# Gather products of the next block laid in pieces between the up products of the running block

**Profile.** How to read it: one execution, slowest core, us unless ns; L and a number is a source line. 1 busy time by engine, 2 the same in 40 slices (tenths; PEclk the granted TensorE clock), 3 DMA queues, 4 the chain that set the end, 5 groups by cost and what they waited for, 6 DMA issues and landing times.

```text
span 2184.3 us, 27627 instructions
## 1 busy us (share of the span) xinstructions
PE 2051.4 (94%) x11216; PEld 1641.4 (75%) x11216; DVE 1310.5 (60%) x1929; ACT 957.2 (44%) x1524; POOL 110.5 (5%) x116
## 2 busy tenths in 40 slices
PE   6999999997999988999999989999898999989997
PEld 2468767765888666887999977888886888857886
DVE  3354832246888666555787785554786554847554
ACT  2224331014888355443454445444454444454442
POOL 1000000000000020000010112000020000020000
PEclk8999999998999989999999999999999999989999
DMA  8142443533899424454543333545433545414451
GB/s 345 58 154 87 159 178 134 205 121 140 318 346 345 160 97 154 176 190 158 189 174 131 140 117 135 185 182 182 165 136 135 188 178 190 157 68 171 176 192 58
DMA packets 48895, 370.06 MB, mean 169 GB/s; under 512 B 5579, under 2 KB 5750, under 8 KB 9921
## 3 DMA queue, kind: packets, MB, share of 16 engines
q1 hardware_dynamic: 43632, 349.20, 43.5%
q0 software_dynamic: 4848, 18.64, 2.6%
q10 hardware_dynamic: 288, 0.47, 0.1%
HBM read 367.23 MB, written 1.05 MB: 169 GB/s over the span
## 4 chain that ended last, share of the span: by engine, by line
PE 85%; DVE 9%; ACT 4%; issue 1%; DMA 1%; POOL 0%; SPq 0%; ACTq 0%; DVEq 0%
PE pg L477 53%; PE pd L477 26%; PE pm L477 3%; DVE low L1860 1%; DVE small L2170 1%; DVE rs L2206 1%; PE pm L1061 1%; DVE rs L2205 1%; DMA ring<-in_wstream 1%; DVE rs L2166 1%; PE pm L1201 1%; DVE ar L1964 1%; ACT high L1334 1%; ACT ar L1746 1%; DVE xs L2215 1%
## 5 line engine op out<-in xcount | busy, mean ns | idle before, releaser
L1860 DVE TENSOR_TENSOR low<-ring,high 128x1024 fp32r<-128x1024 f32 x536 | 644.8, 1230 | 296.8 <-ACT high L1334 295.8
L1334 ACT CAST high<-ring 128x1024 fp32r<-128x1024 f32 x536 | 547.7, 1049 | 302.6 <-PE pd L477 120.2
L477 PE MATMUL pg<-high,xs 128*128 128x512 f32 (+1 forms) x1984 | 574.4, 368 | 21.8 <-DVE xs L2215 13.2
L477 PEld LDWEIGHTS pg<-high,xs 128*128 128x128 f32 x1984 | 361.3, 192 | 87.5 <-issue 20.0
L477 PE MATMUL pg<-low,xs 128*128 128x512 f32 (+1 forms) x992 | 362.9, 366 | 0.0
L477 PE MATMUL pd<-high,hid 128*128 128x512 f32 x864 | 282.4, 396 | 5.6 <-DVE hid L2336 5.6
L477 PE MATMUL pg<-xs,high 128*128 128x256 f32 x1344 | 242.2, 283 | 0.0
L477 PEld LDWEIGHTS pg<-low,xs 128*128 128x128 f32 x992 | 190.4, 192 | 29.7
L477 PEld LDWEIGHTS pg<-xs,high 128*128 128x128 f32 x1344 | 206.2, 188 | 5.3 <-issue 5.3
L477 PE MATMUL pg<-rh,ring 128*128 128x256 f32 (+1 forms) x832 | 205.4, 406 | 0.0
L477 PEld LDWEIGHTS pd<-high,hid 128*128 128x128 f32 x864 | 162.5, 188 | 45.1 <-DVE hid L2336 6.6
(11 more groups left out here) (365 smaller groups left out, 2183.6 us busy)
## 6 DMA issues: line engine op xcount, KB each, us to landing
ring<-in_wstream SPq DMA_DIRECT2D x208, 1024.0 KB, 4.8
ring<-in_wstream SPq DMA_DIRECT2D x31, 2048.0 KB, 7.7
ring<-in_experts SPq DMA_DIRECT2D x60, 1024.0 KB, 4.9
gb<-in_long_rows POOLq DMA_DIRECT2D x21, 512.0 KB, 4.5
hdec<-in_hy_decay POOLq DMA_DIRECT2D x4, 512.0 KB, 6.7
rh<-in_xt SPq DMA_DIRECT2D x1, 1024.0 KB, 11.7
rh<-in_ctx SPq DMA_DIRECT2D x1, 1024.0 KB, 20.1
cx<-in_cx_tables POOLq DMA_DIRECT2D x1, 1024.0 KB, 5.0
```

What stands on the lines that cost most here:

```text
L477: ins = nc.tensor.matmul(dst, lhs, rhs, start=start, stop=stop, skip_group_check=skip)
L1334: nc.scalar.copy(high[:, (s - split0) % NHIGH, :], ring[:, s % NRAW, :]).then_inc(S("high_done"), 1)
L1860: V.tensor_tensor(low[:, s % NRAW, :], ring[:, s % NRAW, :], high[:, (s - split0) % NHIGH, :].bitcast(F32), ALU.subtract).then_inc(S("low_ ...
```

**Starting point.**

| what | value |
|---|---|
| median of 3 runs | 2178.09 us |
| profiled execution, its own time | 2186.12 us |
| span of the profiled execution | 2184.3 us, 27627 instructions |
| TensorE (PE) busy | 2051.4 us, 94% of the span |
| VectorE (DVE) busy | 1310.5 us, 60% |
| ScalarE (ACT) busy | 957.2 us, 44% |
| chain of work that ended last | PE 85%, DVE 9%, ACT 4%, issue 1%, DMA 1% |
| granted TensorE clock, mean | 0.968 of full speed |

**Reference program.**

```python
def hier_moe(h, lp):
    """Two-level routing: top-1 expert group, then top-2 experts inside it; SwiGLU experts."""
    ...
    p_top, g_sel = lax.top_k(jax.nn.softmax(g_logits, axis=-1), 1)
    ...
    e_top, e_sel = lax.top_k(e_in_group, MOE_TOPK)
    w_sel = p_top * jax.nn.softmax(e_top, axis=-1)
    ...
    hg = jnp.einsum("nd,edh->neh", t, lp["moe_w_gate"])
    hu = jnp.einsum("nd,edh->neh", t, lp["moe_w_up"])
    a = jax.nn.silu(hg) * hu * combine[..., None].astype(t.dtype)
    return jnp.einsum("neh,ehd->nd", a, lp["moe_w_down"]).reshape(B, L, D)
```

**Modification.** The gather of block `b+1` is cut in eight pieces of two products; a piece stands before the up products of each of the eight `k` of the third step. ScalarE takes the first half of the gathered block before that step's silu, and the second half after it; it does the split of unit `UP[u] + 9` ahead of both. VectorE makes the low halves after that step's product with the shares (`block_raw`) instead of before it. The gather of block 0 keeps its place and order.

```diff
@@ -946,24 +946,24 @@
                     last = mm(pm[0][:, T + t * P:T + (t + 1) * P], sort[:, t:t + 1].to_broadcast([P, P]), ident, True, True)
                 last.then_inc(S("sorting"), 1)
 
-            def gather_block(b):
-
-                pe.wait_ge(S("sorted"), SORTED["slots_hot" if b else "first_hot"])
-                if b == 1:
-                    pe.wait_ge(S("sorted"), SORTED["shares_out"])
-                elif b:
-                    pe.wait_ge(S("y_out"), 2 * b - 2)
-                for h in range(2):
-                    for j in range(4):
-                        kk = 4 * h + j
-                        for t in range(TT):
-                            last = mm(pd[:, 2 * (b % 2) + h, j * P:(j + 1) * P], xh[:, t, kk * P:(kk + 1) * P],
-                                      slot_hot[:, t, b, :], t == 0, t == 1)
+            def gather_part(b, kk):
+
+                if kk == 0:
+                    pe.wait_ge(S("sorted"), SORTED["slots_hot" if b else "first_hot"])
+                    if b == 1:
+                        pe.wait_ge(S("sorted"), SORTED["shares_out"])
+                    elif b:
+                        pe.wait_ge(S("y_out"), 2 * b - 2)
+                h, j = kk // 4, kk % 4
+                for t in range(TT):
+                    last = mm(pd[:, 2 * (b % 2) + h, j * P:(j + 1) * P], xh[:, t, kk * P:(kk + 1) * P],
+                              slot_hot[:, t, b, :], t == 0, t == 1)
+                if j == 3:
                     last.then_inc(S("gathered"), 1)
 
             def up_block(u, parts):
 
-                b, _ = block_of(u)
+                b, j = block_of(u)
                 for i in parts:
                     if i == 0 and u >= 2:
                         pe.wait_ge(S("h_raw"), 2 * (u - 1))
@@ -971,6 +971,8 @@
                         pe.wait_ge(S("xb_ready"), 2 * b + i // 2 + 1)
                     w = weights(UP[u] + i)
                     for k in (2 * i, 2 * i + 1):
+                        if j == 2 and b < BLOCKS - 1:
+                            gather_part(b + 1, k)
                         for l, r in ((0, 0), (0, 1), (1, 0)):
                             c = (k % 2) * 512
                             last = mm(pg[u % 2][:, :], xb[:, b % 2, l, k, :], w[r][:, c:c + 512],
@@ -1014,7 +1016,8 @@
 
                 logit_columns()
                 rank_tokens()
-                gather_block(0)
+                for kk in range(KT):
+                    gather_part(0, kk)
                 for u in range(STEPS):
                     b, j = block_of(u)
                     up_block(u, (0,))
@@ -1023,8 +1026,6 @@
                     up_block(u, (1,))
                     if u == 0:
                         slot_shares()
-                    if b < BLOCKS - 1 and j == 2:
-                        gather_block(b + 1)
                     if u == 6:
                         slot_rows()
                     up_block(u, (2, 3))
@@ -1643,9 +1644,9 @@
                 nc.scalar.copy(hid[:, u % 2, 0, :, 0:P], pm[u % 2][:, 0:T].rearrange("p (i t) -> p i t", t=P)
                                ).then_inc(S("hid_high"), 1)
 
-            def take_block(b):
-
-                for h in range(2):
+            def take_block(b, halves=(0, 1)):
+
+                for h in halves:
                     act.wait_ge(S("gathered"), 2 * b + h + 1)
                     if b:
                         act.wait_ge(S("xb_ready"), 2 * (b - 1) + h + 1)
@@ -1673,10 +1674,12 @@
                     split_to(UP[u] + 9)
                     if b and j == 1:
                         take_output(b - 1)
+                    split_to(UP[u] + 10)
                     if b < BLOCKS - 1 and j == 2:
-                        take_block(b + 1)
-                    split_to(UP[u] + 10)
+                        take_block(b + 1, (0,))
                     block_silu(u)
+                    if b < BLOCKS - 1 and j == 2:
+                        take_block(b + 1, (1,))
                 block_high(STEPS - 1)
                 split_to(DOWN[STEPS - 1] + 5)
                 take_output(BLOCKS - 1)
@@ -2390,10 +2393,10 @@
                     split_to(UP[u] + 9)
                     if u == 6:
                         find_tokens()
+                    split_to(UP[u] + 10)
+                    block_raw(u)
                     if b < BLOCKS - 1 and j == 2:
                         lower_block(b + 1)
-                    split_to(UP[u] + 10)
-                    block_raw(u)
                 block_low(STEPS - 1)
                 split_to(DOWN[STEPS - 1] + 5)
 
```

**Predicted.** TensorE was taken to set the pace where the change acts, with ScalarE and VectorE off the path. The terms summed to zero within a few tenths of a microsecond, giving 2178.0 us, between 2174.0 and 2184.0 us.

**Effect.** New time over old: 1.0026, so close to no change.

The changed kernel takes 2188.34 us, the median of 20 runs (2182.18 to 2191.24); beside it the kernel before takes 2180.99 us, also of 20 runs (2175.10 to 2191.57). The ratio is 1.0026 with a 95% interval of 1.0016 to 1.0036: slower by about 5.7 us, clear of zero; the two medians themselves lie 7.35 us apart. The kernel before, at 2180.99 us over 20 runs, is 2.90 us above the median of its first three runs. The two traces must not be compared by their spans, because each shows one execution: that of the kernel before took 2186.12 us, over its median, and that of the changed kernel 2182.18 us, the fastest of its 20.

What follows compares the result with a forecast made beforehand.

Steps and rivals of the forecast that it cites:

- no change as the likeliest case: Whole kernel: time within 0.3% of before, chance 0.86; faster by over 0.3%, 0.07; slower by over 0.3%, 0.07.
- a sum of zero: Whole kernel: the change's effects add up to zero, give or take a few tenths of a microsecond.
- That pieces cost what one run does: Gather on TensorE: eight pieces of four instructions between up products should still cost 3.57 us, like one run.
- the 28 breaks: Up products on TensorE: seven added breaks in each of four blocks, together worth 0.3 us either way.
- That ScalarE's and VectorE's order is off the path: Third step: 2.12 us ahead of the next splits on ScalarE fits into 4.7 us before the down product's load.
- late splits in all four blocks: TensorE in four blocks: 2.12 us each, 8.5 us in all, ending at 2186.6 us; slower by over 0.3%: 0.07.

**Why the prediction was wrong.**

The prediction was 2178.0 us, in a range of 2174 to 2184 us, with no change as the likeliest case; the kernel came out at 2188.34 us against 2180.99 us, ratio 1.0026 [1.0016, 1.0036]. Of the 10.3 us between 2178.0 and 2188.34 us, 2.9 us are the kernel before itself, whose first three runs had a lower median than the 20; the rest, 7.35 us between the medians or some 5.7 us by the ratio, is the change. By the ratio the change stays within the 0.3% that the prediction held likeliest, but it is a loss clear of zero where a sum of zero was forecast.

**Main cause.** The change lets TensorE leave the expert steps 0.37 us later, and the untouched code behind them then meets a lower granted clock: from the start of the scatter to the end of the first layer's 56 products it takes 107.99 us instead of 102.27 us, 5.72 us more, at clocks of 0.83 instead of 1.00 and 0.57 instead of 0.76 in two 20 us windows. The 56 products alone took 20.55 us instead of 16.50 us. The kernel before with nothing added but 0.45 us of repeated products took 107.96 us there, at 0.83 and 0.57, and its time rose by a ratio of 1.0015 [1.0002, 1.0028]; a second trace of the change has 107.99 us, and a second one of the kernel before 102.26 us.

**That pieces cost what one run does: right within a few tenths.** The prediction took 0.11 us an instruction from the two-instruction turns and the long run, and gave 0.3 us either way for the 28 breaks added to the up products. A piece of four took 0.45 us, the steps grew from 175.62 to 175.99 us, 0.37 us or 0.09 us a block: a little over the 0.3 us, and within the few tenths that its sum allowed.

**That ScalarE's and VectorE's order is off the path: right in the changed kernel, for too large a slack.** The prediction measured the delay from the second half of the gathered block, now taken after the silu, 2.12 us, against weights that a down product needs 4.7 us later. It named the wrong load there: by the kernel's order of units, the first split behind that half is that of the second unit of the down weights, read six products after that load, so that this slack was larger still. The nearer reader was another: the low part of the hidden values ended at 563.68 us for a load at 563.77 us, 0.09 us of slack. With the new order but the gather in one run, TensorE did wait for it, four times, and the steps grew by 3.08 us. With the pieces but the old order it waited four times for the product with the shares, and the steps grew by 1.07 us, some 0.7 us of it from these waits. So each half of the change alone puts these engines on the path, and both together don't. The rival that the prediction named, late splits in all four blocks at 8.5 us, did not happen in the changed kernel: its end near 2186.6 us was close, its mechanism was not.

**The step that failed: that a sum of zero in the steps is a sum of zero for the program.** The prediction counted only where the code changed and assumed that the rest takes as long whenever it begins. The page of the kernel before showed the mean granted clock at 0.968, so some 70 us' worth of full clock (an estimate, 0.032 x 2184) were missing elsewhere in the program. Where the low stretches fall moved with the exit from the steps: the 56 products behind it took 16.50 us after the old exit and 20.55 us after one 0.37 us later. The range, read off three runs that spread over 6.5 us, took their spread for noise and left no room for a change in that.

**How firm this is.** That a delay of 0.37 to 0.45 us lengthens the 108 us behind the steps by 5.7 us rests on five traces: two of the kernel before (102.27 and 102.26 us), two of the change and one with the piece made twice (107.99, 107.99 and 107.96 us). The loss does not simply grow with the delay: traces whose steps were longer by 2.31 us (the change with one piece made five times) and by 3.08 us (the new order alone) took 103.19 and 102.34 us there. Nor is it known whether the delay alone decides: the pieces alone (1.07 us longer, 105.71 us) and the kernel before with one piece made five times (1.99 us longer, 107.86 us) had entered the steps on a clock of 0.66 from 530 to 540 us, ahead of every edit, where the other seven traces had 1.00. Which way is the common one for each kernel is not known.

That this stretch makes the loss of the whole kernel is argued from size: 0.37 + 5.72 = 6.1 us against 5.7 us by the ratio. What comes behind is open. From the end of the 56 products to the end of the span, the two traces of the kernel before take 1365.5 and 1363.2 us and the two of the change 1357.4 and 1366.3 us, so later stages move by up to 9 us either way, and whether they give back a part on average cannot be read from two traces each. The runs meant to show that a longer delay is cheaper (1.0001 [0.9985, 1.0017] and 1.0011 [0.9990, 1.0032]) were too scattered to prove it by time alone. Why the granted clock follows the exit in this way was not tried.

**What to carry to other kernels.**

Where the mean granted clock is below 1, a shift of a few tenths of a microsecond can cost over ten times itself in the stages behind it (here 0.37 us cost 5.72 us), with no instruction of those stages changed: lay the two chains against each other at fixed places behind the change, and read the clock of each window before explaining a difference by the code. Read it ahead of the change too, to see that both executions came to it alike. Before a small gain or loss is credited to a reordering, run the old kernel with the same delay put in by repeated work. Slack must be measured to the nearest reader of everything that a moved task delays, not to that of the first item in its queue.

**What the hardware showed.**

- The granted clock went to its lower level behind equal waits in one kernel and not in the other: after the same wait of 1.79 us for `xs`, products ran at 1.00 throughout in the kernel before, and in the changed one fell after about 1.5 us (rounds of three products went from 0.35 to 0.64 us, 1.8 times as long, where the two levels, 2.4 and 1.2 GHz, are a factor of 2 apart).
- Executions of one kernel differ, and the longer ones show the lower mean clock: among 35 of the kernel before on one chip, the shortest took 2175.57 us at 0.977 and the longest 2191.9 us at 0.966. The 20 of the changed kernel spread over 9.1 us and the 20 of the kernel before over 16.5 us, and two traces of the change differ by about 9 us behind the first 56 products. The Trainium skill, page "TensorE: Matmul & The Clock Gate", section "Part 1: The HAM clock gate (the "warmup" mystery)", says that the clock is cut to half unless recent activity releases it, that its ratio takes two values only, and that the watching is free-running, so that one kernel can differ from run to run. The spread fits that; no run here shows that the free-running watch is its reason.
- Against that spread, the stretch right behind the steps repeats to 0.01 us for the same kernel (102.27 and 102.26 us; 107.99 and 107.99 us), although the two executions reached the turn of the second step 0.26 us apart in the kernel before (540.65 and 540.39 us) and 1.25 us apart in the changed one (538.85 and 537.60 us). Why these differences are gone there was not tried.
- An execution can come to the same code on another clock with nothing changed ahead of it: from 530 to 540 us the mean granted clock was 1.00 in seven traces and 0.66 in two.
